# Attention and output block: ScalarE copies the chunk outputs, VectorE multiplies by the inverse sums later, and one convolution changes its stage

## The chip, the cores and the metric

One core of one Trainium2 chip runs the kernel. The metric is the device time of one execution in microseconds. Three runs of the kernel before gave 2720.02, 2722.7 and 2726.36 us, so the median is 2722.7 us.

## The reference

The reference is one layer of a hybrid decoder for a prompt of 2048 rows (D_MODEL 1024) and for eight sample rows. All is fp32. What bears on the change:

```
p = h @ w_in                                   # one input projection, split among the groups
u = c_c * h_c;  y_conv = b_c * causal_conv(pad(u), conv_w)          # width 256
s = q·k * scale + c_q - c_k, causal;  y_fox = softmax(s) @ v        # 8 heads of 64, 2048 keys
y_mem = softmax(q_m·mem_k * scale) @ mem_v                          # 4 heads of 64, 256 keys
y = concat(_normalize(y_conv), _normalize(y_fox), _normalize(y_mem)) * out_norm_g
x = x + y @ w_out                              # _normalize: x / sqrt(mean(x^2) + eps), over each group
x = x + (silu(n2 @ w_gate) * (n2 @ w_up)) @ w_down                  # n2 = rmsnorm(x)
```

The softmax divides each head's output by its row's sum. That division is what the change moves.

## The kernel before

The program runs five stages, one after the other, each closed by a barrier of all engines: the input projection (`project_all`), attention (`attend`), the output block (`combine`), `gate_up` and `down`. The order of work on each engine is written out by hand; engines meet only at semaphores. Matmuls that need fp32 accuracy split an operand into a high half (ScalarE copies it, rounded) and a low half (VectorE subtracts) and run three products.

**Attention.** The rows stand in 16 tiles of 128, four tiles are a chunk. The work is a list of slots, and in each slot every engine does its part. A unit is 128 keys of one chunk: TensorE turns the probabilities into PSUM (L1424), ScalarE copies the high half (L1485), VectorE makes the low half (L1601), and three slots later TensorE multiplies by the values (L1413, L1414). Beside the units run the pieces of later rows: scores (L1398, L1399), VectorE's minimum with the decay (L1566; L1554 for memory heads) and ScalarE's exponential (L1466), which also sums each row. The eight fox heads have 40 units each, the four memory heads have 8 units each, two to a chunk. When a chunk's last unit is summed in `ps_out`, ScalarE copies it out (L1478), TensorE folds its two halves and turns it (L1440), and VectorE takes the reciprocals of the four row sums (L1607), waits for them, and multiplies the folded output into `o_out` (L1612). SyncE stores that to `scratch.fox` or `scratch.mem` (L1260) two slots later. There are 48 such chunks.

GpSimd works in the same stage through 64 groups of pages of the cached values for the sample rows (L1333 to L1350), and through the gated convolutions of the row tiles 0 to 3 (`conv` in `attend`, L1310 to L1318, five instructions each): numbers 0 and 1 before the last page group, 2 and 3 after it. SyncE's queue is in order. It loads the pages (L1193), heads and convolution inputs (L1230, L1231), and stores convolutions 1 to 3 (L1235) and the outputs. At the end it loads the memory heads' outputs of tile 0 back into `y_first` (L1282, behind the wait for the stores of chunk 0), because row tile 0 is normalised in this stage: ScalarE's `first_square` (L1454), GpSimd's root (L1356, L1359) and ScalarE's L1538.

**Output block.** For each of 17 tiles k (the last is the sample): load y (L1726 to L1728; from tile 4 on the convolution is computed here by GpSimd, L1859 to L1868, from inputs that SyncE loads ahead, L1734 and L1736), square (L1938), root on GpSimd (L1873, L1876), normalise (L1946), turn (L2136), split (L1954, L2012), 48 matmuls (L2191 to L2193), residual (L2019), then the next normalisation of x (L1961, L1883, L1966) and its turn (L2147, L2029). Tile 1's square, tile 1's normalisation and the splits of the eight weight slices (L1926 on ScalarE, L2006 on VectorE) share ScalarE and VectorE while TensorE computes tile 0, slice by slice. TensorE turns tile 1 ahead of slice 6 of tile 0, and turns tile k+1 ahead of slice 4 of every later tile. GpSimd does, in iteration k, the root of tile k, the convolution of tile k+1 and the root of x of tile k-2, in that order.

The few lines by which the order of the start of the output block is set (ScalarE, L1968 to L1977):

```
split_hi(0)
turned_hi(0)
for d in range(1, RAWS + 1):
    split_hi(d)
square(1)
split_hi(RAWS + 1)
split_hi(RAWS + 2)
normalise(1)
for d in range(RAWS + 3, DT):
    split_hi(d)
```

## Time and profile before

| what | value |
|---|---|
| median of three runs | 2722.7 us |
| profiled execution's own time | 2722.7 us |
| its span, first to last instruction | 2721.0 us |
| mean granted TensorE clock | 0.989 of full speed |
| TensorE matmul busy | 2613.9 us (96%) |
| VectorE busy | 1880.4 us (69%) |
| GpSimd busy | 1723.2 us (63%) |
| ScalarE busy | 1196.5 us (44%) |

Times in the rows are microseconds from the first instruction of the profiled execution. A group of instructions by line gives the busy time of all of them, the mean nanoseconds of one, and the idle time of the engine just ahead of them with what ended it. In the timeline each row is a start, a duration, an engine (a q behind it: its queue or sequencer), the line, the operation, what it writes and reads, and in brackets the idle time ahead of it. Attention lasts from 536.4 to 1124.4, the output block from there to 1364.9; tile 1's products begin at 1142.8.

### The profile page before, as it was taken

Reading aid. Unit: us, or ns where it says so; the run is one execution under the profiler, and the core shown is the slowest. Engines: PE = TensorE matmul, PEld = TensorE weight load, DVE = VectorE, ACT = ScalarE, POOL = GpSimd, SP = SyncE. Lnnn points to the kernel's source line nnn. Section 1 sums busy time; section 2 is a strip of 40 time slices with the busy share of each in tenths; the row PEclk is TensorE's granted clock in tenths of the full one; section 3 lists DMA queues with packets and bytes.
Section 4 is the critical chain, followed back from the end, with each engine's and each line's share of the span. In section 5 each row is a group of like instructions: output and inputs, shape, how many; then the busy total and the mean of one; then the engine's idle time right before and its main releaser. Section 6 shows DMA issues by size and latency. Waiting matters only on the chain. (4 is left out here: it accounts for less than half of the span.)

```text
span 2721.0 us, 42353 instructions
## 1 busy us (share of the span) xinstructions
PE 2613.9 (96%) x14722; PEld 2358.4 (87%) x14722; DVE 1880.4 (69%) x2510; ACT 1196.5 (44%) x2104; POOL 1723.2 (63%) x1004
## 2 busy tenths in 40 slices
PE   8999999989999998899999998999999999999998
PEld 7999898877777777787789998999999997888887
DVE  5366687488888888632387888787887784454564
ACT  4222321377777787744453334333433332222343
POOL 3477688489999999664656776677656660222232
PEclk9999999999999999999999999999999999999999
DMA  6587899566667676775636343534345536755564
GB/s 209 175 257 254 268 299 299 167 180 178 176 184 189 186 189 176 238 259 181 195 105 174 115 132 114 174 114 132 115 119 153 154 105 201 244 171 179 181 228 139
DMA packets 471718, 497.17 MB, mean 183 GB/s; under 512 B 173179, under 2 KB 360566, under 8 KB 470474
## 3 DMA queue, kind: packets, MB, share of 16 engines
q1 hardware_dynamic: 450722, 468.96, 57.0%
q10 hardware_dynamic: 20496, 24.45, 2.6%
q8 instruction: 118, 1.93, 0.3%
q0 software_dynamic: 288, 1.05, 0.1%
q14 instruction: 94, 0.77, 0.1%
HBM read 397.06 MB, written 94.16 MB: 181 GB/s over the span
## 5 line engine op out<-in xcount | busy, mean ns | idle before, releaser
L2793 PE MATMUL ps_gate_up<-h_hi,w_hi 128*128 128x344 f32 (+1 forms) x1584 | 509.6, 322 | 14.8 <-DVE h_lo L2659 13.5
L2794 PE MATMUL ps_gate_up<-h_lo,w_hi 128*128 128x344 f32 (+1 forms) x1584 | 507.2, 320 | 0.0
L2795 PE MATMUL ps_gate_up<-h_hi,w_lo 128*128 128x344 f32 (+1 forms) x1584 | 506.4, 320 | 0.0
L2793 PEld LDWEIGHTS ps_gate_up<-h_hi,w_hi 128*128 128x128 f32 x1584 | 299.2, 189 | 18.0 <-DVE h_lo L2659 15.5
L2794 PEld LDWEIGHTS ps_gate_up<-h_lo,w_hi 128*128 128x128 f32 x1584 | 299.6, 189 | 0.0
L2795 PEld LDWEIGHTS ps_gate_up<-h_hi,w_lo 128*128 128x128 f32 x1584 | 299.5, 189 | 0.0
L881 PE MATMUL ps_proj<-w_hi,h_lo 128*128 128x428 f32 (+1 forms) x800 | 284.0, 355 | 0.0
L1601 DVE TENSOR_TENSOR split_halves<-ps_turned,split_halves 128x512 fp32r<-128x512 f32 (+1 forms) x352 | 210.5, 614 | 63.0 <-ACT split_halves L1485 60.5
L2987 POOL TENSOR_TENSOR stock<-common 128x512 f32<-128x512 f32 x55 | 83.2, 1521 | 264.6 <-DMA common<-in_w_down 264.5
L2518 POOL TENSOR_TENSOR stock<-common 128x512 f32<-128x512 f32 x64 | 103.4, 1616 | 230.3 <-DVE w_lo L2644 230.3
L3189 PE MATMUL ps_down<-wd_hi,split_halves 128*128 128x512 f32 x616 | 241.6, 392 | 6.0 <-DVE wd_lo L3097 5.9
L3190 PE MATMUL ps_down<-wd_lo,split_halves 128*128 128x512 f32 x616 | 240.9, 391 | 0.0
L3191 PE MATMUL ps_down<-wd_hi,act_lo 128*128 128x512 f32 x616 | 240.7, 391 | 0.0
L1485 ACT ACTIVATE split_halves<-ps_turned 128x512 fp32r<-128x512 f32 (+1 forms) x352 | 186.0, 539 | 108.5 <-PE ps_turned L1424 94.1
L3035 ACT ACTIVATE split_halves<-stock 128x768 fp32r<-128x768 f32 (+2 forms) x114 | 83.3, 776 | 302.5 <-PE ps_down L3191 288.5
L1424 PE MATMUL ps_turned<-ident,probs 128*128 128x128 f32 x1216 | 194.2, 277 | 15.2 <-DVE split_halves L1601 9.5
L3113 DVE TENSOR_TENSOR acc<-acc,ps_down 128x512 f32<-128x512 f32 x96 | 62.3, 683 | 201.4 <-PE ps_down L3191 201.4
L1424 PEld LDWEIGHTS ps_turned<-ident,probs 128*128 128x128 f32 x1216 | 144.1, 141 | 59.0 <-DVE split_halves L1601 22.5
L528 POOL TENSOR_TENSOR stock<-stock,q_row 128x2048 f32<-128x2048 f32 x32 | 157.3, 4924 | 28.9 <-DMA stock<-in_cache_k 28.9
L2644 DVE TENSOR_TENSOR w_lo<-stock,w_hi 128x2048 fp32r<-128x2048 f32 x64 | 158.8, 2481 | 24.2 <-ACT w_hi L2567 24.2
L730 DVE TENSOR_REDUCE part_scores<-stock 128x32 f32<-128x2048 f32 x48 | 109.4, 2284 | 85.9 <-POOL stock L528 85.3
L1333 POOL TENSOR_TENSOR common<-common,lead 128x2048 f32<-128x2048 f32 x43 | 156.2, 3632 | 18.1 <-DMA common<-in_cache_v 18.0
(400 smaller groups left out, 7282.9 us busy)
## 6 DMA issues: line engine op xcount, KB each, us to landing
stock<-in_cache_k SPq DMA_DIRECT2D x192, 256.0 KB, 3.5
common<-in_cache_v SPq DMA_DIRECT2D x172, 256.0 KB, 3.1
stock<-act_combined SPq DMA_DIRECT2D x56, 704.0 KB, 4.3
common<-in_w_gate SPq DMA_DIRECT2D x33, 1024.0 KB, 5.3
common<-in_w_up SPq DMA_DIRECT2D x33, 1024.0 KB, 6.0
common<-in_w_down SPq DMA_DIRECT2D x44, 512.0 KB, 5.9
page_v<-in_cache_v SPq DMA_DIRECT2D x84, 256.0 KB, 3.0
common<-in_w_in SPq DMA_DIRECT2D x44, 428.0 KB, 5.0
```

Of the source, the lines that this page charges most:

```text
L528: pool.tensor_tensor(part, part, query, ALU.mult).then_inc(s.pool_done, 1)
L881: mm = pe.matmul(ps[:, bank, 0:w], a_lo, w_hi[:, d, :], start=False, stop=(j == 3 and d == 1))
L1424: turned = pe.transpose(out[:, r * P:(r + 1) * P], probs(u.head, QCH * u.ch + r, u.j * P, (u.j + 1) * P), c.ident[:])
L1485: act.activation(a.p_hi[:, m % PARTS, r0 * P:], ps_t[:, bank_of["unit", m], r0 * P:], ACT.Copy).then_inc(s.t_hi, 1)
L1601: dve.tensor_tensor(a.p_lo[:, m % PARTS, r0 * P:], ps_t[:, bank_of["unit", m], r0 * P:], a.p_hi[:, m % PARTS, r0 * P:].bitcast(F32), ALU.s ...
L2644: dve.tensor_tensor(shape(w_lo[g % 2][:, 0:4]), shape(combos_second if g == 1 else combo), shape(w_hi[g % 2][:, 0:4]).bitcast(F32), ALU.su ...
L2793: pe.matmul(acc, a_hi, h_hi[:, d, :], start=d == 0, stop=False)
L2794: pe.matmul(acc, a_hi, h_lo[:, d, :], start=False, stop=False)
L2795: mm = pe.matmul(acc, a_lo, h_hi[:, d, :], start=False, stop=d == H - 1)
L3189: pe.matmul(out, a_hi[:, n % 2, j, :], w_hi[:, slot, :], start=first, stop=False)
L3190: pe.matmul(out, a_hi[:, n % 2, j, :], w_lo[:, slot, :], start=False, stop=False)
L3191: mm = pe.matmul(out, a_lo[:, n % 2, j, :], w_hi[:, slot, :], start=False, stop=end)
```

## The change

In attention the reciprocal and multiplication of each chunk leave VectorE. ScalarE copies the folded output unscaled from PSUM into `o_out`. The exponentials sum into a tile `inverse` that holds 12 heads x 16 row tiles and lives on into the output block; VectorE inverts a head's 16 sums in place, once a head. VectorE multiplies tile 0's fox part (128x512) and memory part (128x256) by the inverses at the end of attention, and in the output block the 768 columns of each of tiles 1 to 15 (`scale_heads`). ScalarE's squares wait for these instead of for the loads. `CONVS` goes from 4 to 3: convolution 3 and its store leave attention, and its four input loads and five GpSimd instructions go to the output block's iteration for tile 3. At the start of the output block one weight slice's high half goes ahead of tile 1's square, and `scale_heads(1)` goes between the low halves of slices 5 and 6. Several small tiles get other places (`fold`, `low`, `first_low` in an unused part of `probs`; the sample's sums in the page list's tile; `seq_of_page` in `y_first`), and the two copies that make `fold` move from the projection to the start of attention.

```
-CONVS = 4
+CONVS = 3
...
-    conv_load = {k: page_slot(AHEAD) + at for k, at in enumerate((-4, -2, 4, 8))}
-    conv_save = {k: page_slot(AHEAD) + at for k, at in ((1, 6), (2, 13), (3, 17))}
+    conv_load = {k: page_slot(AHEAD) + at for k, at in enumerate((-4, -2, 4))}
+    conv_save = {k: page_slot(AHEAD) + at for k, at in ((1, 6), (2, 13))}
...   attend, ScalarE
-                                       accum_out=a.sums[:, parity, i:i + 1]).then_inc(s.probs, 1)
+                                       accum_out=a.inverse[:, piece.head, i:i + 1]).then_inc(s.probs, 1)
...
                     if n == last_chunk + 4:
                         act.wait_ge(s.conved, 1)
-                        act.wait_ge(s.fox_ahead, 16)
+                        act.wait_ge(s.first_scaled, 1)
                         for m in range(2):
                             first_square(m)
+                    u = ended_at(n - 2)
+                    if u:
+                        k = chunk_index[u.head, u.ch]
+                        act.wait_ge(s.o_ready, k + 1)
+                        if u.head:
+                            act.wait_ge(stored[u.ch], 16 * u.head)
+                        act.activation(a.o_out[:, u.ch, :, :], ps_t[:, bank_of["fold", k], 0:QCH * HD].rearrange("p (r d) -> p r d", d=HD),
+                                       ACT.Copy).then_inc(s.o_out, 1)
...
-                act.wait_ge(s.mem_ahead, 16)
+                act.wait_ge(s.first_scaled, 2)
                 first_square(2)
...   attend, VectorE
+                def first_scaled(h0, h1):
+                    own = y_first[:, CW + h0 * HD:CW + h1 * HD].rearrange("p (h d) -> p h d", d=HD)
+                    dve.tensor_tensor(own, own, a.inverse[:, h0:h1, 0:1].to_broadcast([P, h1 - h0, HD]), ALU.mult).then_inc(s.first_scaled, 1)
...
                     u = ended_at(n - 2)
                     if u:
-                        k, parity = chunk_index[u.head, u.ch], u.head % 2
-                        part = slice(QCH * u.ch, QCH * u.ch + QCH)
-                        dve.reciprocal(a.inv[:, part], a.sums[:, parity, part]).then_inc(s.inverted, 1)
-                        dve.wait_ge(s.inverted, k + 1)
-                        dve.wait_ge(s.o_ready, k + 1)
-                        if u.head:
-                            dve.wait_ge(stored[u.ch], 16 * u.head)
-                        dve.tensor_tensor(a.o_out[:, u.ch, :, :], ps_t[...], a.inv[:, part]..., ALU.mult).then_inc(s.o_out, 1)
+                        if u.ch == NT // QCH - 1:
+                            dve.wait_ge(s.probs, exp_index[u.head, NT - 1] + 1)
+                            dve.reciprocal(a.inverse[:, u.head, :], a.inverse[:, u.head, :]).then_inc(s.inverted, 1)
+                    if n == last_chunk + 4:
+                        dve.wait_ge(s.fox_ahead, 16)
+                        dve.wait_ge(s.inverted, FH)
+                        first_scaled(0, FH)
+                dve.wait_ge(s.mem_ahead, 16)
+                dve.wait_ge(s.inverted, FH + MH)
+                first_scaled(FH, FH + MH)
...   combine, ScalarE
-                        act.wait_ge(y_in[k % 3], y_landed(k))
+                        act.wait_ge(s.y_scaled, k)
...
                 for d in range(1, RAWS + 1):
                     split_hi(d)
+                split_hi(RAWS + 1)
                 square(1)
-                split_hi(RAWS + 1)
                 split_hi(RAWS + 2)
                 normalise(1)
...   combine, VectorE
+                def scale_heads(k):
+                    own = y[k % 3][:, CW:].rearrange("p (h d) -> p h d", d=HD)
+                    dve.wait_ge(y_in[k % 3], y_landed(k))
+                    dve.tensor_tensor(own, own, c.inverse[:, :, k:k + 1].to_broadcast([P, FH + MH, HD]), ALU.mult).then_inc(s.y_scaled, 1)
...
                 for d in range(1, DT - 2):
                     split_lo(d)
+                scale_heads(1)
                 for d in range(DT - 2, DT):
                     split_lo(d)
                 for k in range(N):
                     if k >= 1:
                         split(k)
+                    if k + 2 < NT:
+                        scale_heads(k + 2)
                     if k >= 1:
                         residual(k - 1)
```

## Rows read from the trace of the kernel before

**Rows 1.** Busy time by stretch: us, PE PEld DVE ACT POOL, clock, DMA share, GB/s
```profile
536.40:1058.00 521.60, 484.78 (x3020) 403.60 (x3020) 448.50 (x864) 397.98 (x765) 497.27 (x179) 0.98 0.67 182
1058.00:1106.00 48.00, 43.76 (x326) 39.29 (x326) 39.88 (x67) 40.63 (x127) 46.75 (x23) 1.00 0.78 208
1106.00:1124.40 18.40, 11.44 (x70) 8.76 (x70) 6.00 (x15) 9.01 (x20) 15.10 (x17) 0.97 0.47 133
1124.40:1142.80 18.40, 16.41 (x64) 13.28 (x65) 12.49 (x12) 15.00 (x27) 4.35 (x19) 0.75 0.99 329
1142.80:1364.90 222.10, 219.02 (x1067) 168.07 (x1065) 77.58 (x106) 97.62 (x211) 128.80 (x163) 1.00 0.67 212
```

**Rows 2.** What TensorE waited for from 575 to 1054: us, times, longest
```profile
PE ps_scores L1398 <- DVE q_lo L1580: 7.8, 7, 1.5
PE ps_turned L1424 <- DVE split_halves L1601: 7.5, 11, 2.4
```

**Rows 3.** What GpSimd waited for from 560 to 1120
```profile
POOL common L1333 <- DMA common<-in_cache_v: 5.7, 2, 4.2
POOL page_v L1333 <- DMA page_v<-in_cache_v: 2.1, 1, 2.1
```

**Rows 4.** Groups of instructions by line and shape, whole span
```profile
L1612 DVE TENSOR_TENSOR o_out<-ps_turned,inverse 128x256 f32<-128x256 f32 x48 | 20.4, 424 | 10.6 <-DVE inverse L1607 5.2 <-issue 4.3
L1607 DVE RECIPROCAL inverse<-row_sums 128x4 f32<-128x4 f32 x48 | 8.0, 166 | 0.0
L597 ACT ACTIVATE stock<-ps_proj 128x256 f32<-128x256 f32 x4 | 1.4, 378 | 3.1 <-PE ps_proj L881 3.1
```

**Rows 5.** Timeline of the end of attention
```profile
1113.18 0.73 POOL L1318 TENSOR_TENSOR common<-common 128x256 f32<-128x256 f32 x1
...
1114.17 0.60 ACT L1478 ACTIVATE stock<-ps_out 128x512 f32<-128x512 f32 x1 [0.69 <-PE ps_out L1414]
1114.31 1.03 SPq L1260 DMA_DIRECT2D mem<-o_out  x2
...
1117.78 1.10 PE L1440 MATMUL ps_turned<-fold,stock 128*128 128x64 f32 x8
...
1120.01 0.33 SPq L1235 DMA_DIRECT2D conv<-page_v  x1
...
1120.38 0.43 SPq L1282 DMA_DIRECT2D lead<-mem  x1
...
1122.44 0.42 ACT L1454 ACTIVATE probs<-lead 128x256 f32<-128x256 f32 x1 [3.96 <-DMA lead<-mem]
...
1122.85 1.53 ACT L1538 ACTIVATE lead<-lead,first_root 128x256 f32<-128x256 f32 x3
```

**Rows 6.** Timeline of the output block's tile 0, and the start of tile 2
```profile
1132.06 0.42 ACT L1938 ACTIVATE squares<-y 128x256 f32<-128x256 f32 x1 [0.25 <-DMA y<-mem]
...
1132.32 1.28 DVE L2006 SCALAR_TENSOR_TENSOR wo_lo<-x_res,mix_gain,wo_hi 128x1024 fp32r<-128x1024 f32 x1
...
1135.58 1.51 ACT L1946 ACTIVATE y_normed_odd<-y,rstd 128x256 f32<-128x256 f32 x3
...
1139.14 1.04 PE L2136 MATMUL ps_turned<-ident,y_normed_odd 128*128 128x128 f32 x8
...
1154.89 0.40 PE L2191 MATMUL ps_y<-wo_hi,split_halves 128*128 128x512 f32 x1
```

**Rows 7.** VectorE's low half of the values in attention: ns min/median/max
```profile
L1593 DVE TENSOR_TENSOR v_stacked<-stock,v_stacked x12: 583/2260/4436, 545.9 to 1095.1; 128x1024 fp32r<-128x1024 f32 x8, 128x128 fp32r<-128x128 f32 x4
```

**Rows 8.** Loads of y, L1728, issue to landing
```profile
DMA to landing us min/median/max: 2.9/5.2/8.5
```

**Rows 9.** Groups by line and shape, 1142.8 to 1364.9
```profile
L1861 POOL TENSOR_TENSOR stock<-stock 128x768 f32<-128x768 f32 x12 | 22.0, 1831 | 0.9
L2019 DVE TENSOR_TENSOR x_res<-ps_y,x_res 128x1024 f32<-128x1024 f32 x16 | 19.6, 1225 | 63.9 <-PE ps_y L2193 63.9
L1966 ACT ACTIVATE x_normed<-x_res,x_rstd 128x1024 f32<-128x1024 f32 x16 | 18.4, 1152 | 23.8 <-POOL x_rstd L1883 23.8
```

More of the change, by code:

```diff
@@ L128, in finish_constants @@
     dve.tensor_copy(c.causal_r[:], causal[:])
-    dve.tensor_copy(c.fold[0:HD, :], c.ident[0:HD, 0:HD])
-    dve.tensor_copy(c.fold[HD:P, :], c.ident[HD:P, HD:P])
     for k in range(P // PAGES):
@@ L1437, in _ @@
                         pe.wait_ge(s.o_copied, k + 1)
+                        if not k:
+                            pe.wait_ge(s.fold_made, 2)
                         out = bank(("fold", k))
                         for r in range(QCH):
-                            mm = pe.matmul(out[:, r * HD:(r + 1) * HD], a.o_t[:, k % 2, r * P:(r + 1) * P], c.fold[:], start=True, stop=True)
+                            mm = pe.matmul(out[:, r * HD:(r + 1) * HD], a.o_t[:, k % 2, r * P:(r + 1) * P], a.fold, start=True, stop=True)
                         mm.then_inc(s.o_ready, 1)
@@ L1567, in lows @@
                                              a.neg_cum[:, piece.p0:piece.p1], -1.0, start, ALU.add, ALU.min, low).then_inc(s.min, 1)
+                for half in (slice(0, HD), slice(HD, P)):
+                    dve.tensor_copy(a.fold[half], c.ident[half, half]).then_inc(s.fold_made, 1)
+                def first_scaled(h0, h1):
+                    own = y_first[:, CW + h0 * HD:CW + h1 * HD].rearrange("p (h d) -> p h d", d=HD)
+                    dve.tensor_tensor(own, own, a.inverse[:, h0:h1, 0:1].to_broadcast([P, h1 - h0, HD]), ALU.mult).then_inc(s.first_scaled, 1)
                 dve.memset(a.q_lo[HD:P, :].bitcast(F32), 0.0).then_inc(s.low_zeroed, 1)
@@ L1687, in combine @@
         ss, rstd = sb("sum_squares", [P, N, 3]), sb("rstd", [P, N, 3])
-        sm, ones_8 = sb("sums", [P, NS + NM]), sb("ones_8", [P, DB])
-        small, wide = sb("small", [P, 2, FH]), sb("wide", [P, DB, FH])
+        listed, at = c.pages[:].bitcast(F32), 0
+        sm, at = listed[:, at:at + NS + NM], at + NS + NM
+        ones_8, at = listed[:, at:at + DB], at + DB
+        small, at = listed[:, at:at + 2 * FH].rearrange("p (a h) -> p a h", a=2), at + 2 * FH
+        wide = listed[:, at:at + DB * FH].rearrange("p (b h) -> p b h", b=DB)
         h_out = sb("h_turned", [P, 2, DT, P])
@@ L1866, in conv @@
                     pool.wait_ge(s.conv_step, steps + 4)
-                    pool.wait_ge(s.normed, k - 3)
+                    if k == 3:
+                        pool.wait_ge(s.turned, 2)
+                    else:
+                        pool.wait_ge(s.normed, k - 3)
                     pool.tensor_tensor(y[k % 3][:, 0:CW], total_u[:], gate[:, k % 2, :], ALU.mult).then_inc(s.conv, 1)
@@ L1971, in _ @@
                     split_hi(d)
+                split_hi(RAWS + 1)
                 square(1)
-                split_hi(RAWS + 1)
                 split_hi(RAWS + 2)
                 normalise(1)
-                for d in range(RAWS + 3, DT):
-                    split_hi(d)
+                split_hi(RAWS + 3)
                 for k in range(1, N):
@@ L3271, in decoder_step @@
             project_all(nc, c, io, scratch, dec, shared, common, key_pages, last_page, fox_head(0), y_first)
+            probs = sb("probs", [P, 2, QCH, SEQ])
+            past_rows = probs[:, 1, 0, SEQ - (QCH - 1) * P:]
             a = group(q=shared.q, k=shared.k, v=shared.v, neg_cum=shared.decay, k_st=sb("k_stacked", [P, SEQ], F32R),
                       q_hi=sb("q_hi", [P, SEQ], F32R), q_lo=sb("q_lo", [P, SEQ], F32R), v_st=sb("v_stacked", [P, 2, NT, P], F32R),
-                      probs=sb("probs", [P, 2, QCH, SEQ]), p_hi=halves[:, 0:2 * D].rearrange("p (k n) -> p k n", k=4), p_lo=halves[:, 2 * D:4 * D].rearrange("p (k n) -> p k n", k=4),
-                      o_t=shared.o_t, kept=shared.o_t.rearrange("p b (e c) -> p (b e) c", e=2), o_out=sb("o_out", [P, QCH, QCH, HD]), low=sb("low", [P, 2, NT]),
-                      first_low=sb("first_low", [P, NT]), sums=sb("row_sums", [P, 2, NT]), inv=sb("inverse", [P, NT]),
+                      probs=probs, low=past_rows[:, 0:2 * NT].rearrange("p (a t) -> p a t", a=2), first_low=past_rows[:, 2 * NT:3 * NT], fold=past_rows[:, 3 * NT:3 * NT + HD], p_hi=halves[:, 0:2 * D].rearrange("p (k n) -> p k n", k=4), p_lo=halves[:, 2 * D:4 * D].rearrange("p (k n) -> p k n", k=4),
+                      o_t=shared.o_t, kept=shared.o_t.rearrange("p b (e c) -> p (b e) c", e=2), o_out=sb("o_out", [P, QCH, QCH, HD]), inverse=c.inverse,
                       page_v=[first[:, k].rearrange("p d n -> p (d n)").rearrange("p (j n) -> p j n", j=4) for k in range(2)] + [sb("page_v", [P, 4, FW])[:]], page_sum=shared.sums, row=shared.row)
```

14 lines of the change are left out of this document (6 added, 8 removed).

## The prediction

> **What bounds the kernel now.** I read the stretches first. In attention's long part, 536.4 to 1058, TensorE is busy for 484.8 of 521.6 us and GpSimd for 497.3; VectorE has 448.5 and ScalarE 398.0 [rows 1]. In the memory heads, 1058 to 1106, all four are above 80%. At the end, 1106 to 1124.4, TensorE is busy for only 11.4 of 18.4 us. In the output block it is busy for 219.0 of 222.1 us after tile 0. So attention is a race of two chains, TensorE's and GpSimd's, and its last 18 us are a chain of latencies.
>
> Second, the waits. From 575 to 1054 TensorE waited 7.8 + 7.5 = 15.3 us for VectorE in the two largest items [rows 2]. VectorE is therefore a small stall here, not the bound. GpSimd waited 5.7 + 2.1 = 7.8 us for pages, in three waits [rows 3], and is otherwise dense (497.3 busy of 521.6, and 46.8 of 48.0 in the memory heads [rows 1]), so what it has to do sets a floor under the end of the stage.
>
> Third, the timeline of the end [rows 5]. Convolution 2 ends at 1113.18 + 0.73 = 1113.91. Convolution 3 runs until SyncE can store it at 1120.01. Behind that store stands the load of tile 0's memory part, 1120.38, which lands at 1122.44 and releases ScalarE's last square; from there 1.94 us bring the stage to its end at 1122.85 + 1.53 = 1124.38. TensorE's last fold ended at 1117.78 + 1.10 = 1118.88. The stage thus ends on GpSimd's convolution 3 through SyncE's order, 5.5 us behind TensorE.
>
> **The change part by part.**
>
> *VectorE's 48 multiplications and reciprocals go.* 48 x (0.424 + 0.166) = 28.3 us of work, and 10.6 us of idle ahead of the multiplications [rows 4]. Twelve reciprocals return, at 0.17 to some 0.2 us each: 2 us. On the path counts only what TensorE waited for, 15.3 us [rows 2], and most of these waits follow stretches in which VectorE had caught up since the last chunk. Bounds: 0 and 15.3 us. I take 3 us (about 0.4 us for each of eight heads), nearer to 0, as VectorE had 73 us of idle in the 521.6.
>
> *ScalarE's 48 copies are added.* The nearest row is a copy of 128x256 from PSUM, 0.378 us [rows 4]: 48 x 0.378 = 18.1 us. In the fox heads ScalarE is free for 124 of 521.6 us and its next instruction needs TensorE's next turn, which stands behind the fold anyway: 32 copies for nothing, or 12.1 us if none were hidden. In the memory heads ScalarE is busy for 40.6 of 48.0 us [rows 1] in an order that leaves only latencies between its instructions, and the copy stands ahead of the chunk copy L1478 that starts that loop's next turn. Ten to twelve chunks lie in that stretch: up to 12 x 0.378 = 4.5 us. VectorE's relief gives some back. I take 2.5 us.
>
> *The tail.* ScalarE's first two squares now wait for VectorE's multiplication of tile 0's fox part. It takes some 0.65 us (128x512, between 0.424 for 256 and 1.225 for 1024 columns [rows 4, 9]) and starts after the last low half, some 1 us ahead of L1478, which ran at 1114.17 with only 0.69 us of idle ahead of it [rows 5]. The two squares, 1.2 us by 0.42 for the third [rows 5], now end at 1115.0 to 1115.6, and the copy of a chunk (0.38) follows them ahead of L1478. The tail of TensorE's chain moves by 1.2 to 1.8 us; I take 1.8.
>
> *Convolution 3 goes from attention.* The store at 1120.01 goes, so the load of the memory part may go behind the store of chunk 0 (issued 1114.31 [rows 5], some 2 us to land): about 1116.5. It lands at 1118.6, VectorE multiplies until 1119.1: GpSimd's floor under the last square is 1119.4 or so. TensorE's chain gives the fold's end at 1118.88 - 3.0 + 2.5 + 1.8 = 1120.2, the last copy at 1120.65, the square there, and with the same 1.94 us the stage ends at 1122.6 instead of 1124.38: **-1.8 us**. Bounds: the floor, 1119.4 + 1.94 = 1121.3 (-3.1); and with no relief and copies at full price in the memory heads, 1118.88 + 4.5 + 1.8 + 0.45 + 1.94 = 1127.6 (+3.2). Two 64x64 copies at the start of attention stand beside the first turns; 0 to +0.3 us, taken as 0. The moved tiles and the projection's two copies fewer: 0, -0.3 at most.
>
> *The output block's first tile.* Before, tile 1's square began when its load had landed, 1132.06, and normalisation began 3.52 us later, 1135.58, for 1.51 us; TensorE's turn of tile 1 came at 1139.14, 2 us after the end of that [rows 6], so it waited for nothing. After, the square waits for scale_heads(1), and that stands behind the low halves of slices 4 and 5: 1132.32 + 2 x 1.28 = 1134.9. Its own price, by the line through 0.424 (256) and 1.225 (1024 columns), is 0.96 us for 768: 1135.85. Normalisation then starts at 1139.4 and ends at 1140.9. The turn of tile 1 and the slices 6 and 7 behind it are 1.8 us late. The last slice's two halves follow the normalisation on ScalarE (1024 columns, as L1966's 1.15 [rows 9]) and VectorE (1.28), ending at 1143.4, which adds 0.2. Sum: **+2.0 us** for the start of tile 1 (bounds +0.8, if the multiplication costs 0.5 and the weights' halves come earlier, and +3.5).
>
> *Convolution 3 in the output block.* SyncE issues four more loads ahead of tile 3's rows, 1.8 us of its queue and 0.9 MB on DMA engines that are busy to 0.99 at this time [rows 1]. On GpSimd five instructions, 2 x 1.83 + 3 x 0.73 = 5.9 us [rows 5, 9], come between the root of tile 2 and the root of x of tile 0, and ScalarE does not split tile 2 before that x is normalised. Tile 2's square follows scale_heads(2) at 1143.4 + 0.96 = 1144.4; its root is done 3.3 us later, 1147.7; convolution to 1153.6, root of x about 1 us (my estimate: it is shorter than the root in the 3.52 us above, which has three columns and takes 3.52 less the squares), L1966 1.15 us [rows 9], a high and a low half 1.3 us: 1157.1. TensorE's end of tile 1 is at 1142.8 + 2.0 + 12.1 = 1156.9 (tile 1 began at 1142.8 and tile 2 at 1154.89 [rows 1, 6]). If the inputs land late (a load of y takes 2.9 to 8.5 us [rows 8]) the convolution starts up to 3 us later and TensorE waits as much. Also scale_heads(3) may hold residual(0) until tile 3's rows land. Bounds 0 and +4; I take **+1.3 us**.
>
> *The other multiplications.* Tiles 2 to 15 cost 14 x 0.96 = 13.4 us on VectorE, which is idle for 63.9 us ahead of its residuals, 4 us a tile [rows 9], and the multiplication stands just there. Taken as 0; if that cover were gone, 13.4. From tile 4 on GpSimd does what it did. ScalarE's x normalisation already waited 23.8 us for GpSimd, 1.5 us a tile, so this loop has little slack [rows 9].
>
> What sharing of SBUF costs is seen in attention: the same subtraction of 128x1024 takes from 1.2 up to 4.4 us beside GpSimd's work, the small shape from 0.58 [rows 7]. The Trainium skill (SBUF — State Buffer, section SBUF: two separate sides) says that a VectorE instruction with two SBUF inputs and a GpSimd instruction take a shared port pair for the whole instruction and the other blocks. The trace agrees with that. By it each scale_heads, whose inputs are both in SBUF, could wait for one instruction of a convolution and GpSimd for it, while the L1612 that it replaces read PSUM. What that would make here is the fourth case below.
>
> **Sum.** -1.8 + 2.0 + 1.3 = +1.5 us on the profiled execution's own time of 2722.7 us, which is also the median of the runs and 1.7 above its span: 2724.2, so 2724 us.
>
> **The rivals.**
>
> *A: the gain at the barrier and the later start of the output block cancel* (above): 2724, own range 2719 to 2729. For it: both ends are visible chains. Chance 0.60.
>
> *B: faster. VectorE's relief reaches the path.* TensorE gains all 15.3 us [rows 2], the pages come early enough that GpSimd's 7.8 us of waits go too [rows 3], and so the floor falls: the stage ends at 1121.3 - 7.8 = 1113.5 (-10.9), the output block costs +2.0: 2714. Against it: the waits for pages lie at the very start, where nothing is saved yet. With half of that: 2719. Chance 0.16.
>
> *C: slower. ScalarE becomes attention's bound.* Copies unhidden, 18.1 us [rows 4], with the tail's 1.8 and no relief: the fold ends at 1138.8, the stage at 1141.2 (+16.8); half of the copies: +8, and the output block at +3.3. That gives 2734, and it decides from the point at which more than some 8 us of copies stay on the path. For it: ScalarE's loop in the memory heads. Against: 124 us of idle in the fox heads. Chance 0.13.
>
> *D: slower. The added multiplications lengthen the output block's loop.* A GpSimd instruction of a tile waits for scale_heads, 0.96 us a tile for the nine tiles or so that have no slack beside TensorE, or scale_heads waits for y and holds the residual: 9 x 0.96 = 8.6, less a few us of slack, about +5 beside A's +1.5: 2729. Against it: GpSimd is at one-column work when VectorE multiplies, so they meet seldom. Chance 0.11.
>
> **How the numbers follow.** A measurement here tells about 0.2%, 5.4 us, from no change: 2717.3 to 2728.1 is the same. A holds most of its weight there (0.60 gives 0.52 same, 0.02 faster, 0.06 slower); B gives 0.11 faster, 0.05 same; C 0.12 slower and 0.01 same; D half each, 0.05. So faster 0.13, same 0.63, slower 0.24. The range takes A and the nearer parts of B, C and D: 2716 to 2733.
>
> **What would show it.** In attention: VectorE's busy time less by some 25 us, ScalarE's more by 18; TensorE's busy time the same; the load L1282's successor at 1116 to 1118; the memory heads' chunks some 0.3 us further apart; the stage's end at 1121 to 1124. In the output block: the turn of tile 1 waits about 1.5 to 2 us for ScalarE's normalisation, and tile 2's first matmul waits 0 to 4 us for its split. Wrong it would be if TensorE's waits in the fox heads fell by more than 8 us, if attention ended after 1126, or if TensorE had gaps at tiles 4 and later.

## The result, and the profile after

The kernel after runs in 2728.54 us (median of 20 runs, 2721.62 to 2735.59), the kernel before, timed beside it, in 2723.58 us (20 runs, 2715.52 to 2731.3). The ratio is 1.002, with a 95% interval of 1.0012 to 1.0029: slower by some 5 us. The profiled execution of after took 2722.87 us with a span of 2721.2, which is 5.7 us less than its own median. So its trace shows where time moved, and only a part of how much.

I cut both traces at four events: VectorE's first fill of `q_lo` (start of attention), the first turn of the output block (L2136 before, L2166 after), TensorE's first product of `gate_up`, and the start of `down`. Each figure is a difference of two such starts, in us. "Again" are second profiled executions of the same two kernels.

| stretch | before | before again | after | after again |
|---|---|---|---|---|
| start to attention | 536.74 | 538.06 | 533.67 | 539.02 |
| attention | 588.34 | 588.29 | 588.06 | 587.38 |
| output block | 239.87 | 240.14 | 242.92 | 242.67 |
| of it: to tile 1, tile 1 to tile 2 | 17.75, 12.06 | 18.02, 12.07 | 19.31, 13.75 | 20.78, 12.07 |
| gate and up | 902.58 | 903.57 | 903.54 | 902.22 |
| down and end | 453.45 | 453.32 | 452.96 | 453.32 |

The first row is not touched by the change but for two small copies, and it moves by several us from one execution to the next of the same kernel. In the first pair of profiles it is 3.07 us shorter after, and so it hides the loss. Without it, after is 3.2 us longer in the first pair and 0.3 in the second. With only the two stages that the change touches the sums are +2.8 and +1.6. Attention itself is made of parts that move apart: in the second pair its fox heads were 1.8 us shorter after, and its last fold ran at the lower clock, which took 1.7 us back (shown under the first experiment).

The stretches of after, from the same limits as [rows 1] (columns as there):

```profile
536.40:1058.00 521.60, 485.11 (x3029) 404.01 (x3030) 434.18 (x809) 407.41 (x799) 500.09 (x180) 0.98 0.67 181
1058.00:1106.00 48.00, 43.75 (x321) 38.61 (x319) 32.59 (x44) 42.50 (x135) 46.40 (x24) 1.00 0.72 194
1106.00:1124.40 18.40, 11.35 (x71) 8.36 (x70) 5.56 (x10) 12.02 (x27) 6.56 (x10) 0.96 0.60 183
1142.80:1364.90 222.10, 217.54 (x1062) 167.03 (x1061) 94.36 (x119) 96.72 (x212) 136.31 (x167) 1.00 0.66 210
```

VectorE is relieved by 14.3 us in attention's long part and by 7.3 in the memory heads; ScalarE has 9.4 and 1.9 more. The limits are the same in both traces while attention starts 3.07 us earlier after; from the start of attention to the turn of tile 0, VectorE went from 494.4 to 473.6 us (-20.8) and ScalarE from 447.6 to 461.5 (+13.9), where I had expected some -25 and +18. TensorE's busy time in the long part is the same. In the output block VectorE has 16.8 us more and GpSimd 7.5, which are the multiplications and convolution 3.

What TensorE waited for from 575 to 1054, in us, times, longest. These lines answer [rows 2]:

```profile
PE ps_scores L1396 <- DVE q_lo L1595: 7.8, 7, 1.5
PE ps_turned L1422 <- DVE split_halves L1616: 7.6, 11, 2.5
PE ps_turned L1422 <- ACT stock L1540: 1.3, 3, 0.5
```

The two largest waits are what they were, 7.8 and 7.5 us, though VectorE does 21.6 us less before 1106. The third line is a new wait for ScalarE: L1540 is its copy of the sample's row sums, which now stands behind the chunk copies.

Groups by line and shape, whole span (count, busy us, mean ns, idle ahead). The first is the copy, 392 ns against the 378 that I took from [rows 4]; the multiplication of a tile takes 949 ns, against my 0.96 us (ten of the fifteen are in the second group; the other five are written as `lead`, tile 3's among them):

```profile
L1534 ACT ACTIVATE o_out<-ps_turned 128x256 f32<-128x256 f32 x48 | 18.8, 392 | 12.5 <-PE ps_turned L1440 12.5
L2034 DVE TENSOR_TENSOR y<-y,inverse_sums 128x768 f32<-128x768 f32 x10 | 9.5, 949 | 0.0
L2034 DVE TENSOR_TENSOR lead<-lead,inverse_sums 128x768 f32<-128x768 f32 x5 | 5.5, 1091 | 4.0 <-DMA lead<-mem 4.0
```

The timeline of after: two waits in the fox heads, the end of attention, and the output block (start, duration, engine, line; in brackets the idle time and its releaser). It answers [rows 5] and [rows 6]:

```profile
592.36 0.69 DVE L1595 SCALAR_TENSOR_TENSOR q_lo<-ps_turned,q_hi 64x512 fp32r<-64x512 f32 x1 [0.29 <-ACT q_hi L1495]
...
593.11 0.33 PE L1396 MATMUL ps_scores<-k_stacked,q_hi 128*128 128x128 f32 x1 [1.05 <-DVE q_lo L1595]
...
595.56 3.63 POOL L1331 TENSOR_TENSOR common<-common,lead 128x2048 f32<-128x2048 f32 x1
...
596.72 3.55 DVE L1608 TENSOR_TENSOR v_stacked<-stock,v_stacked 128x1024 fp32r<-128x1024 f32 x1
...
600.19 0.68 DVE L1616 TENSOR_TENSOR split_halves<-ps_turned,split_halves 128x512 fp32r<-128x512 f32 x1
...
600.92 0.55 PE L1422 MATMUL ps_turned<-ident,probs 128*128 128x128 f32 x3 [1.55 <-DVE split_halves L1616]
...
1111.51 0.68 DVE L1582 TENSOR_TENSOR lead<-lead,inverse_sums 128x512 f32<-128x512 f32 x1
...
1112.29 0.42 ACT L1454 ACTIVATE probs<-lead 128x256 f32<-128x256 f32 x1 [1.42 <-DVE lead L1582]
...
1113.58 0.58 ACT L1478 ACTIVATE stock<-ps_out 128x512 f32<-128x512 f32 x1
...
1114.11 0.51 SPq L1280 DMA_DIRECT2D lead<-mem  x1
1114.22 0.50 PE L1411 MATMUL ps_out<-split_halves,v_stacked 128*128 128x512 f32 x1 [1.68 <-ACT stock L1478]
...
1116.29 0.42 DVE L1582 TENSOR_TENSOR lead<-lead,inverse_sums 128x256 f32<-128x256 f32 x1 [3.93 <-DMA lead<-mem]
...
1117.18 1.10 PE L1440 MATMUL ps_turned<-probs,stock 128*128 128x64 f32 x8
1118.32 0.38 ACT L1534 ACTIVATE o_out<-ps_turned 128x256 f32<-128x256 f32 x1 [1.39 <-PE ps_turned L1440]
1118.60 0.57 ACT L1540 ACTIVATE stock<-ps_turned 1x512 f32<-1x512 f32 x1
1119.08 0.40 ACT L1454 ACTIVATE probs<-lead 128x256 f32<-128x256 f32 x1
...
1119.48 1.53 ACT L1546 ACTIVATE lead<-lead,first_root 128x256 f32<-128x256 f32 x3
...
1135.60 1.52 ACT L1968 ACTIVATE y_normed_odd<-y,rstd 128x256 f32<-128x256 f32 x3 [0.72 <-POOL rstd L1898]
...
1137.22 1.06 PE L2166 MATMUL ps_turned<-ident,y_normed_odd 128*128 128x128 f32 x8 [1.38 <-issue]
...
1144.52 1.84 POOL L1878 TENSOR_TENSOR stock<-stock 128x768 f32<-128x768 f32 x1 [0.88 <-DMA stock<-out_proj]
...
1145.52 1.66 DVE L2034 TENSOR_TENSOR lead<-lead,inverse_sums 128x768 f32<-128x768 f32 x1 [3.97 <-DMA lead<-mem]
1146.44 2.46 POOL L1880 TENSOR_TENSOR stock<-stock 128x768 f32<-128x768 f32 x1
...
1147.10 1.21 DVE L2046 TENSOR_TENSOR x_res<-ps_y,x_res 128x1024 f32<-128x1024 f32 x1
...
1150.60 0.74 POOL L1890 TENSOR_TENSOR lead<-conv_sum,stock 128x256 f32<-128x256 f32 x1
1151.42 0.19 POOL L1903 TENSOR_SCALAR x_rstd<-x_sum_squares 128x1 f32<-128x1 f32 x1
...
1154.79 0.47 PE L2221 MATMUL ps_y<-wo_hi,split_halves 128*128 128x512 f32 x1 [1.44 <-DVE split_halves L2039]
```

Four things are to be seen. First, in the fox heads, VectorE had nothing to do just before the wait at 593.11 (it waited 0.29 us for ScalarE); the wait at 600.92 stands behind one subtraction that took 3.55 us while GpSimd's L1331 took its 3.63. Neither is a backlog that fewer instructions would shorten. Second, attention no longer ends on SyncE's order: the load of the memory part goes out at 1114.11. Counted from the start of attention that is 580.44 us, 3.2 us earlier than before (1120.38 of [rows 5] is 583.64), while TensorE's last fold ends at 1117.18 + 1.10 = 1118.28. Earlier, at 1112.29, the first squares wait for VectorE, and the copy L1478 behind them costs TensorE 1.68 us at 1114.22. ScalarE's own queue then ends the stage: the copy, the copy of the sample's sums (L1540), the square, the normalisation. Third, the turn of tile 1 waits 1.38 us for the normalisation (1135.60 + 1.52), and tile 2's first matmul waits 1.44 us for a split that stands behind GpSimd's root of x, which follows convolution 3 at once (1150.60 + 0.74, then 1151.42). Fourth, at 1145.52 VectorE and GpSimd block each other, which the section on the steps comes back to.

### The profile page after: what moved, and what is told of

It reads as the page before. It is cut to its first block and busy times, and to the rows that moved or that the text cites. A ratio compares the mean times of both kernels' runs of the same rounds, so it can differ in the third digit from the quotient of the medians.

```text
span 2721.2 us, 42331 instructions
## 1 busy us (share of the span) xinstructions
PE 2615.3 (96%) x14722; PEld 2358.6 (87%) x14722; DVE 1885.7 (69%) x2443; ACT 1208.9 (44%) x2152; POOL 1722.7 (63%) x1004
## 5 line engine op out<-in xcount | busy, mean ns | idle before, releaser
L3219 PE MATMUL ps_down<-wd_hi,split_halves 128*128 128x512 f32 x616 | 241.3, 392 | 5.9 <-DVE wd_lo L3127 5.9
L2674 DVE TENSOR_TENSOR w_lo<-stock,w_hi 128x2048 fp32r<-128x2048 f32 x64 | 158.9, 2483 | 23.9 <-ACT w_hi L2597 23.9
L1331 POOL TENSOR_TENSOR common<-common,lead 128x2048 f32<-128x2048 f32 x43 | 156.1, 3629 | 17.2 <-DMA common<-in_cache_v 17.2
```

Of the source, the lines that this page charges most:

```text
L1331: pool.tensor_tensor(part.rearrange("p a (h d) -> p a h d", d=HD), part.rearrange("p a (h d) -> p a h d", d=HD), weights.unsqueeze(3).to_b ...
L2674: dve.tensor_tensor(shape(w_lo[g % 2][:, 0:4]), shape(combos_second if g == 1 else combo), shape(w_hi[g % 2][:, 0:4]).bitcast(F32), ALU.su ...
L3219: pe.matmul(out, a_hi[:, n % 2, j, :], w_hi[:, slot, :], start=first, stop=False)
```

## The experiments

Ratios are to the kernel before, timed beside the version on the same chip, with their 95% intervals; they are not exactly quotients of medians. The kernel before had a median of 2724.43 us (29 runs) beside the versions up to the convolution alone, 2722.87 (17) beside the next four, and 2724.57 (23) beside those from all three repairs on. These three sets ran on three different chips. "Attention" and "output block" are the stretches of the table above, from one profiled execution each. "Chunk 10.2" is chunk 2 of head 10; heads 8 to 11 are the memory heads.

**Both kernels once more**, to see what repeats.

> The kernel before, profiled again. In the two profiles so far attention begins at 536.7 (before) and 533.7 (after) us, 3.1 earlier after the change. If that is chance of one execution (theory 1), this profile's attention begins anywhere from 533 to 538 and the lengths of attention and output block repeat within 0.5 us. If the changed kernel's projection is really shorter (theory 2), it begins at 536.7 again.

> The changed kernel, profiled and timed again. Theory 1 (the projection's 3.1 us are chance, the output block's later start costs 3.1 us and attention gains 0.3): attention begins anywhere from 533 to 538, attention 588.1 long, turn of tile 0 to the first gate product 242.9 again, and the ratio 1.001 to 1.002. Theory 2 (the projection is shorter by the change): attention begins at 533.7, ratio below 1.000.

Before gave one time of 2725.1 us. After gave 2727.62 us (12 runs), ratio 1.0016 (1.0006 to 1.0026). The loss is there again, and so is the turn of tile 1 that waits. This time tile 1 started 20.78 us after turn 0, not 19.31. The timeline of after, again:

```profile
1141.93 1.07 PE L2166 MATMUL ps_turned<-ident,y_normed_odd 128*128 128x128 f32 x8 [2.25 <-issue]
...
1143.15 0.63 PE L2222 MATMUL ps_y<-wo_lo,split_halves 128*128 128x512 f32 x1
```

The turn came at the same place (15.5 us after turn 0 in both), but TensorE had been idle for 2.25 us instead of 1.38, and then the products took 0.63 us in place of 0.40 until 1146.1: granted clock 0.66 from 1141.7 to 1145.7, part of it at 1.2 GHz. It cost 1.4 us more. Tile 2 then waited for nothing, as it was due later. The two output blocks lose 3.1 and 2.5 us, at different places.

The same execution shows the lower clock once more, at the end of attention:

```profile
1120.99 1.97 PE L1440 MATMUL ps_turned<-probs,stock 128*128 128x64 f32 x8
```

This is the last fold, 1.10 us in the first profile. The granted clock was 0.50 from 1119.1 to 1132.8, where in the first profile it fell only at 1123.1, after the last fold. The distance between the last two folds grew from 2.40 to 3.27 us and the fold by 0.87, together 1.7 us. TensorE's wait of 1.68 us for the squares is the same in both executions. Of the four profiles with after's attention unchanged (these two and the two single repairs of the output block below), two show it. All four profiles with the attention of before, or with only the convolution moved, have a last fold of 1.10 us, and so do the three with the squares one slot later.

**Four convolutions again, all else as after.** `CONVS = 4`, with the load and save slots of before.

> The changed kernel with all four convolutions in attention again. Theory (convolution 3 sets both the end of attention and the start of tile 2): attention ends some 3 to 4 us later against its own start than in the changed kernel, and the wait of 1.44 us ahead of tile 2's products goes, so net 2 us slower than the changed kernel, about +6 us against before (1.0025). Rival (the ScalarE copies are the price, the convolution is free either way): same as the changed kernel within 1 us.

2726.38 us, ratio 1.0012 (1.0 to 1.0023); attention 587.81, output block 241.31 (1.4 over before, all of it in the start of tile 1: 19.36). The medians differ by 2.0 us. The wait at tile 2 is gone with the convolution. The 3 to 4 us that attention was to lose are not in its length, but they are in its end: from the fold of chunk 8.0 to the turn of tile 0 this version takes 69.87 us and after 65.80. The fox heads hid it, as that fold came 4.3 us earlier in this execution (517.94 against 522.26 us from the start of attention). Why is open, so the attention length of this one profile is not evidence that four convolutions cost nothing there.

**The convolution alone, in the kernel before.** The wait of its new iteration is made the one on `turned`:

```
-CONVS = 4
+CONVS = 3
...
-                    pool.wait_ge(s.normed, k - 3)
+                    if k == 3:
+                        pool.wait_ge(s.turned, 2)
+                    else:
+                        pool.wait_ge(s.normed, k - 3)
```

> The kernel before with convolution 3 moved and nothing else. Theory (the convolution alone was worth the 3.4 to 5.5 us behind TensorE's chain at the end of attention, and costs about 0 to 1.4 us at tile 2): 3 us faster than before, ratio 0.999. Rival (the late load of tile 3's rows and the convolution hold tile 2 as much as is gained): ratio 1.000.

2723.31 us, ratio 1.0 (0.9984 to 1.0015). Attention is 583.55, or 4.8 us shorter, and the output block 244.04, 4.2 longer than before. Its timeline:

```profile
1145.29 1.83 POOL L1859 TENSOR_TENSOR stock<-stock 128x768 f32<-128x768 f32 x1 [4.65 <-DMA stock<-out_proj]
...
1152.43 1.15 ACT L1969 ACTIVATE x_normed<-x_res,x_rstd 128x1024 f32<-128x1024 f32 x1 [9.19 <-POOL x_rstd L1886]
...
1154.93 0.47 PE L2194 MATMUL ps_y<-wo_hi,split_halves 128*128 128x512 f32 x1 [3.25 <-DVE split_halves L2015]
```

GpSimd waits 4.65 us for the convolution's inputs with the root of x queued behind it, ScalarE waits 9.19 us for that root, and TensorE 3.25 us. The granted clock is 0.50 for 3.4 us from 1156.3 on, behind that wait.

**The same, with the root of x ahead of the convolution** in that one iteration.

```
+                    if k == CONVS - 1:
+                        x_root(k - 2)
                     if CONVS <= k + 1 < NT:
                         conv(k + 1)
...
-                    if k >= 2:
+                    if k >= 2 and k != CONVS - 1:
                         x_root(k - 2)
```

> The kernel before with convolution 3 moved, and in GpSimd's iteration 2 the root of x of tile 0 ahead of the convolution. Theory (tile 2 waited 3.25 us because GpSimd held that root behind a convolution whose inputs had not landed): that wait is gone, output block 240 us from the turn of tile 0 to the first gate product instead of 244.0, attention 583.5 as with the convolution alone, so 5 us faster than before, ratio 0.998. Rival (tile 3's rows and inputs themselves are late and the wait only moves to tile 3): output block 243 to 244, ratio 1.000.

2719.13 us against 2722.87, ratio 0.9989 (0.9976 to 1.0002). The output block is 239.75, as before, TensorE has no wait above 0.3 us in it after tile 0's first slice, and attention keeps 3.2 us of its gain (585.16). It has the lowest ratio of all versions, but the interval reaches 1, so a gain in time is not shown:

```profile
1141.26 1.23 DVE L2024 TENSOR_TENSOR x_res<-ps_y,x_res 128x1024 f32<-128x1024 f32 x1 [1.31 <-PE ps_y L2198]
...
1144.94 0.19 POOL L1884 TENSOR_SCALAR x_rstd<-x_sum_squares 128x1 f32<-128x1 f32 x1 [2.69 <-ACT x_normed L1966]
1146.62 0.20 DVE L2051 TENSOR_TENSOR sums<-mem_scores 128x32 f32<-128x32 f32 x1
...
1146.74 1.84 POOL L1859 TENSOR_TENSOR stock<-stock 128x768 f32<-128x768 f32 x1 [0.98 <-DMA stock<-out_proj]
```

The residual of tile 0 starts 17.8 us after turn 0, the root is asked for at once, and the convolution runs behind it.

**One repair at a time in the kernel after.** The same order on GpSimd:

> The changed kernel with the root of x of tile 0 ahead of convolution 3. Theory: the wait of 1.44 us ahead of tile 2's products (or its equal) goes, tile 2 begins 31.4 us after the turn of tile 0 instead of 32.9 to 33.1, output block 241.3. Rival (scale_heads(3) holds residual(0) until tile 3's rows land, so the root is late anyway): unchanged, 242.7 to 242.9.

2728.81 us (one time). Tile 1 came late at the lower clock again (20.78), so tile 2 had nothing to wait for, with or without the edit. The output block is 243.29, neither the 241.3 of the theory nor the 242.7 to 242.9 of the rival, and it tells nothing of tile 2. Attention is 589.26, the last fold again 1.97 us at the lower clock.

`scale_heads(1)` two slices earlier (`RAWS` is 4), and `square(1)` back ahead of slice 5's high half:

```
-                for d in range(1, DT - 2):
+                for d in range(1, RAWS):
                     split_lo(d)
                 scale_heads(1)
-                for d in range(DT - 2, DT):
+                for d in range(RAWS, DT):
                     split_lo(d)
```

> The changed kernel with scale_heads(1) ahead of the low half of slice 4 instead of behind that of slice 5, and the high half of slice 5 behind the square again. Theory (the chain low halves, multiplication, square, root, normalisation delays the turn of tile 1): the square begins 2.5 us earlier, the wait of 1.38 to 2.25 us ahead of the turn of tile 1 goes, tile 1 begins 17.8 us after the turn of tile 0 instead of 19.3 to 20.8. Rival (the weights' halves are the limit, and the multiplication only changes places with them): tile 1 at 19 or later.

2726.7 us (one time). Tile 1 starts after 17.95 us, as before the change; tile 2 then waits 1.59 us and the output block is 241.67, 1.25 less than after. Attention is 587.75.

ScalarE's two squares one slot later (`n == last_chunk + 5`):

> The changed kernel with the two squares of tile 0 one slot later on ScalarE, behind the copy of the chunk sum instead of ahead of it. Theory (they hold ScalarE and so TensorE's last chunks): the distance between the folds of the last head's chunks 1 and 2 falls from 3.8 to 2.8 us and the last fold ends 1.0 us earlier; attention 1 us shorter, 586.4 to 587. Rival (the copies themselves are the tail's price): distance unchanged.

2726.68 us (one time). The folds of chunks 11.1 and 11.2 stand 2.78 us apart where they stood 3.77: 1.0 us. Attention is 586.83. The output block, whose code is that of after, took 244.25 us in this execution, with a wait of 0.84 us ahead of the turn of tile 1 and 2.71 at tile 2, at the full clock. So the wait at tile 2 runs from 0 to 2.7 us in executions of the same code.

**All three repairs together.**

> The changed kernel with three edits together: scale_heads(1) early (as scale_early), the root of x of tile 0 ahead of convolution 3 (pool_order), the two squares of tile 0 a slot later (tail_late). Theory: the waits of tile 1 and of tile 2 both go, the output block is 239.9 to 240.5 long as before the change, attention 586.5 to 587; sum 1 us faster than before, ratio 0.999 to 1.000. Rival (with tile 1 on time, tile 3's late rows hold residual(0) and the wait at tile 2 stays): output block 241.5 or more.

2724.63 us, ratio 1.0013 (1.0 to 1.0025); the medians are equal (2724.57 before), so whether it is slower than before is open. Attention falls to 586.10, but the output block is 243.85, not 240 to 240.5. The rival held. The timeline:

```profile
1141.15 0.96 DVE L2036 TENSOR_TENSOR lead<-lead,inverse_sums 128x768 f32<-128x768 f32 x1 [5.40 <-DMA lead<-mem]
...
1142.03 1.22 DVE L2048 TENSOR_TENSOR x_res<-ps_y,x_res 128x1024 f32<-128x1024 f32 x1
...
1147.25 1.82 POOL L1880 TENSOR_TENSOR stock<-stock 128x768 f32<-128x768 f32 x1
1147.45 1.67 DVE L2075 TENSOR_TENSOR pages<-mem_scores 128x32 f32<-128x32 f32 x1
...
1149.87 0.48 PE L2223 MATMUL ps_y<-wo_hi,split_halves 128*128 128x512 f32 x1 [1.54 <-DVE split_halves L2041]
```

`scale_heads(3)` waits 5.40 us for tile 3's rows, and tile 0's residual, ready after 18.0 us, stands behind it until 23.9 us after turn 0 (1142.03; turn 0 at 1118.08). Everything behind the residual is late. A small VectorE instruction that took 0.20 us in the kernel before with the convolution moved and the root ahead takes 1.67 here, until GpSimd's L1880 ends (1149.07), and holds tile 2's low half. Two more waits, 0.45 and 1.30 us, come at tile 3.

**Where the copies stand.** All 48 copies on VectorE, in the kernel after:

> The changed kernel with the 48 copies on VectorE. Theory (VectorE's work per chunk was never on the path in the fox heads): TensorE's gaps from 575 to 1060 sum to 28.5 to 29.5 us, as in before and after; from the fold of head 10's first chunk to the last fold 21.2 us as before, instead of 23.2 in the changed kernel, or 22.2 as the squares still hold ScalarE. Rival (relief of VectorE did speed the fox heads): gaps above 31.

2736.91 us (one time). TensorE's gaps of more than 0.12 us from 575 to 1060 sum to 29.20 us, as expected (29.33 after). From chunk 8.0 to 11.1 it gains 1.1 us on after, so the copy on ScalarE did cost about that there. The two last chunks lose 3.1 us:

```profile
1119.39 0.42 DVE L1625 COPY o_out<-ps_turned 128x256 f32<-128x256 f32 x1 [0.45 <-PE ps_turned L1440]
...
1119.73 0.68 DVE L1582 TENSOR_TENSOR lead<-lead,inverse_sums 128x512 f32<-128x512 f32 x1
...
1120.51 0.42 ACT L1454 ACTIVATE probs<-lead 128x256 f32<-128x256 f32 x1 [2.29 <-DVE lead L1582]
...
1123.18 1.80 PE L1440 MATMUL ps_turned<-probs,stock 128*128 128x64 f32 x8
```

The multiplication for ScalarE's squares now waits behind a copy, the squares behind it, and the chunk's copy L1478 behind them. TensorE runs short of work, and the fold takes 1.80 us in place of 1.00. From 1122.5 to 1129.0 the granted clock is 0.51, the lower of its two levels.

The three repairs with all copies on VectorE:

> The same with the 48 copies on VectorE instead of ScalarE. Theory (in the memory heads and the tail each ScalarE copy delays TensorE by 0.26 us, and VectorE has room): the last fold ends 1.5 to 2 us earlier than in the combination, attention 585 to 585.5, ratio 0.998 to 0.999. Rival (any engine's copy costs the same there): as the combination.

2728.43 us, ratio 1.002 (1.0006 to 1.0034). The squares no longer stand in the tail. From fold 8.0 to the last fold it takes 58.81 us against 60.42 with ScalarE's copies, the 1.5 to 2 us of the theory. But fold 8.0 came 1.7 us later (522.81 against 521.15), and from the last fold's end to the turn of tile 0 it took 0.8 us more (4.20 against 3.42). So attention is 586.92, no better than 586.10, and the output block is 244.44. VectorE's copies are cheaper in the memory heads and gain nothing over the whole stage, in one profile of each.

Each ScalarE copy made twice, the second behind a semaphore set by the first:

> The changed kernel with every ScalarE copy of a chunk made twice, the second behind a wait for the first (0.38 us and some 0.1 to 0.2 more). Theory (in the fox heads ScalarE's idle time hides it, in the memory heads it does not): the fold of head 7's last chunk shifts by less than 1.5 us, and the 16 chunks behind it by 0.3 to 0.5 us each over some ten of them, 3 to 5 us. Rival (copies are hidden everywhere and the tail's squares alone cost): shift below 1 us there; other rival (they cost everywhere): 0.5 x 32 = 16 us more in the fox heads.

2739.64 us (one time). Most folds of heads 8 to 10 move apart by some 0.41 us a chunk (over the 13 chunks to 11.1: 4.7 us). Its timeline there:

```profile
1107.27 0.41 ACT L1534 ACTIVATE o_out<-ps_turned 128x256 f32<-128x256 f32 x1
1107.71 0.38 ACT L1537 ACTIVATE o_out<-ps_turned 128x256 f32<-128x256 f32 x1
1107.99 0.59 ACT L1478 ACTIVATE stock<-ps_out 128x512 f32<-128x512 f32 x1
...
1108.64 0.50 PE L1411 MATMUL ps_out<-split_halves,v_stacked 128*128 128x512 f32 x1 [0.57 <-ACT stock L1478]
```

The second copy puts L1478 0.44 us later (1107.71 against 1107.27), and TensorE waits for it. In heads 8 to 10 a second copy is paid nearly in full; over the 32 chunks of the fox heads the same edit cost some 4 us against after (fold 8.0 starts 4.4 us later), 0.14 a chunk. So a copy on ScalarE is not free in the fox heads either.

## Why the prediction was right or wrong, by its steps

The forecast was 2724 us with a range of 2716 to 2733. The time fell in the range. That is +1.5 us, with "the same" (within 5.4 us) as the likeliest case; the timed runs say +5. The direction of the small number was right and its size was not, and inside it steps of attention that were mis-sized partly cancel: VectorE's relief was taken 1.9 us too good and the copies in the fox heads 1.3 too cheap, the copies in the memory heads 1.5 and the tail 0.8 too dear. That the profiled sum of the two stages, +1.6 and +2.8, lies near +1.5 is in part luck. Starts of the folds (L1440), counted from the start of attention, first pair of profiles:

| chunk | before | after | difference |
|---|---|---|---|
| 8.0 | 521.83 | 522.26 | +0.43 |
| 9.0 | 541.27 | 541.30 | +0.02 |
| 10.0 | 559.85 | 560.34 | +0.49 |
| 11.0 | 573.10 | 574.55 | +1.46 |
| 11.1 | 575.88 | 577.34 | +1.47 |
| 11.2 | 578.64 | 581.11 | +2.47 |
| 11.3 | 581.04 | 583.51 | +2.47 |

- **VectorE's relief: taken as 3 us, measured as about 1, and nothing net of the copies.** This step failed. Waits of TensorE above 0.15 us, from the start of attention to fold 8.0, went from 28.4 to 27.3 us for VectorE and from 6.5 to 7.8 for ScalarE; in the second pair from 28.5 to 27.3 and from 6.5 to 7.8. With the copies on VectorE they are 28.6 and 6.5. So the relief took some 1.1 us off and the copies put 1.3 on. The 1.3 is the same in every profile with ScalarE's single copies (7.8 or 7.9); the 1.1 is not clear of the spread (25.7 to 28.5 in four profiles with the old multiplication, 25.1 to 28.3 in seven with ScalarE's copies). The waits of [rows 2] went from 15.3 to 15.4 us, and TensorE's gaps of more than 0.12 us from 575 to 1060 from 29.31 to 29.33. Fold 8.0 came between 521.2 and 522.0 us from the start of attention in the four, and between 517.9 and 522.3 in the seven, with a median of 521.7 in both; what made two of the seven early is open. The two waits shown above are of two kinds: a chain of latencies from ScalarE through an idle VectorE, and a single subtraction stretched from 1.2 to 3.55 us beside GpSimd, the lengthening of [rows 7]. The removed work touches neither; that the other 16 are of these kinds is not shown. Rival B, at 0.16, fell with it.
- **Copies in the memory heads: taken as 2.5 us, measured as about 1.0** (from +0.43 to +1.47 over 13 chunks, and 1.1 from moving them to VectorE). The mechanism is as predicted, ahead of L1478; in head 10 it shows as 0.25 a chunk. In the second pair the same stretch gives 1.2.
- **The tail: taken as 1.8, measured as 1.0**, and shown by the run with later squares, which takes away exactly that.
- So the last fold moved by +2.47 where my sum had +1.3. Behind it ScalarE had one more instruction that I left out, L1540, and the square came 0.80 us after the fold's end instead of 0.45. Together: -1.8 + 1.17 + 0.35 = -0.3, which is what the stage measured in this pair (588.34 to 588.06). In the second pair it is -0.9: fox heads 1.8 us shorter, the lower clock at the last fold 1.7 us longer. No term of my sum stood for the clock.
- **SyncE's order at the barrier** went as predicted: the memory part was loaded by 1116.29 (VectorE's multiplication), before TensorE's chain ended, and its load went out 580.4 us after the start of attention where I had 1116.5, or 579.8. The convolution alone gives attention 4.8 us in one execution and 3.2 in another. ScalarE's copies and squares take nearly all of it back.
- **Tile 1: +2.0 predicted, +1.56 measured**, with the normalisation 13.87 us after turn 0 (1135.60 - 1121.73) where it was 10.50, +3.4 where I had +3.8; the start of tile 1 was +2.8 late in the execution in which the lower clock followed. That lower clock was not in my sum either.
- **Tile 2: +1.3 predicted, +1.69 measured**, 0 where tile 1 was late itself, and +2.9 in the run with later squares (tile 1 to tile 2 took 15.01 us). The cause is in part as predicted, GpSimd's convolution ahead of the root. What I only named as a possibility, `scale_heads(3)` holding the residual, is the other part: it held it from about 1141 to 1147.10.
- **The multiplications from tile 4 on: 0, as predicted.** TensorE has no gap there. Rival D was wrong about the loop and right about its mechanism, at one tile. VectorE's multiplication took 1.66 us instead of 0.95: it was asked for at 1145.52 and ended at 1147.18, 0.82 us after the end of GpSimd's L1878 at 1146.36. GpSimd's next instruction, issued at 1146.44, took 2.46 us instead of 1.84; the 0.62 more is about what VectorE still had to do (0.74). The Trainium skill (SBUF — State Buffer, section SBUF: two separate sides) says that two such instructions lock each other out for a whole instruction; this trace shows it in both directions.
- Rival C was too dear by far: of 12.1 us of copies in the fox heads 1.3 us appear as waits of TensorE for ScalarE. I had taken 0.

**What stays open.** The two stages explain +1.6 to +2.8 us in the two pairs; the timed runs say +5.0 (interval 3.3 to 7.9, from the ratio) and +3.2 by the medians of the second set (2727.62 against 2724.43; interval 1.6 to 7.1). More profiles of the same code close part of this. The output block of after, unchanged, took 242.92, 242.67, 244.25, 243.36 and 242.80 us, on average 3.2 more than before; attention of after, unchanged, took 588.06, 587.38, 589.26 and 587.75, on average 0.2 less. Together that is +3.0, and 0 to 2 us are left that are in no trace. The profiled execution was 1.3 to 5.7 us under its own median for the kernel after, four convolutions and the three repairs, and 0.2 to 3.5 above for the convolution alone, the one with order, and the three repairs with VectorE's copies. The mean granted clock over the timed runs hints at one part: 0.9863 over 20 runs and 0.9867 over 12 of after, and 0.9872 over 29, 0.9873 over 17 and 0.9870 over 23 of before. A difference of 0.0007 over 2720 us would be 1.9 us (an estimate from these figures), and the last fold and tile 1 are two places where a lower clock was seen. But the three repairs had 0.9881 and a ratio of 1.0013, so this is a hint and not the cause shown.

## What to carry to other kernels

Relief for an engine is worth what the path waits for its backlog, not all that the path waits for it: 20.8 us less work on VectorE took about 1 us off TensorE's waits for it, and the copies put 1.3 us on those for ScalarE. Moving work out of a barrier pays only with the order on each in-order engine redone at the other end: the convolution moved alone was 1.0, with an output block of 244.04 us, and with the root of x put ahead of it 0.9989 (0.9976 to 1.0002), with 239.75. An instruction that waits for a transfer (`scale_heads(3)`) belongs behind whatever is ready and asked for, here the residual of tile 0; that version was not run, so this last point is argued from the traces.

## What the runs showed of the hardware

- The same kernel's first stage took 536.74 and 538.06 us in two executions, and that of after 533.67 and 539.02. A single pair of profiles can hide a loss of 3 us.
- A stall of TensorE of 2.25 us at tile 1 was followed by about 3.4 us at 1.2 GHz, which added 1.4 us, in two executions, and one of 3.25 us at tile 2 likewise; stalls of 1.38, 2.27 (three repairs with VectorE's copies) and 2.71 us (later squares) were not. The same wait of 1.68 us in attention's tail came with the lower clock at the last fold in two of four executions (1.97 us instead of 1.10) and without it in the others. In these runs the length of a stall alone does not say whether the clock falls.
- VectorE and GpSimd lengthened each other by up to a whole instruction: 0.95 to 1.66 us, 1.84 to 2.46, and a 32-column instruction from 0.20 to 1.67.
